# Keys' up-projection: the copy of a turned weight moves ahead of the split of the next weight chunk, two rotary heads behind the first copy

## What was changed

On ScalarE and VectorE the split of chunk 4 + u, which stood ahead of the copy of turned chunk u, now stands behind the copy of turned chunk u + 1. On VectorE the last two rotary heads go behind the first copy. On TensorE the wait for the rotary heads (q_step) moves from the end of u = 0 to the end of the matmuls of u = 2, ahead of the first product that writes the same PSUM bank.

```diff
 # ScalarE
             for u in range(8):
-                if u < 4:
-                    split(C_UK + 4 + u)
                 h = 2 * u
                 act.wait_ge(s.uk_turned, h + 1)
                 if u >= 4:
                     act.wait_ge(s.lq_done, (h - 8) // 4 + 1)
                 act.activation(ukT[:, h % 8, :], mis[0][:, :], ACT.Copy).then_inc(s.uk_even, 1)
+                if 1 <= u <= 4:
+                    split(C_UK + 3 + u)
                 if u >= 2:
                     (latent_queries if u % 2 else query_rows)((u - 2) // 2)
 # VectorE
-            rope(6)
-            rope(7)
             for u in range(8):
-                if u < 4:
-                    split(C_UK + 4 + u)
                 h = 2 * u + 1
                 dve.wait_ge(s.uk_turned, h + 1)
                 if u >= 4:
                     dve.wait_ge(s.lq_done, (h - 9) // 4 + 1)
                 dve.tensor_copy(ukT[:, h % 8, :], mis[1][:, :]).then_inc(s.uk_odd, 1)
+                if u == 0:
+                    rope(6)
+                    rope(7)
+                elif u <= 4:
+                    split(C_UK + 3 + u)
                 dve.wait_ge(s.chunk_used, C_UK + u + 1)
 # TensorE
                     rotate(6)
                     rotate(7)
-                    pe.wait_ge(s.q_step, 24)
                 elif u >= 2:
+                    if u == 2:
+                        pe.wait_ge(s.q_step, 24)
                     (turn_queries if u % 2 else query_rows)((u - 2) // 2)
```

## The computation

```python
def mla_query(xn, pos, w_dq, q_g, w_uq, w_uk):
    cq = rms_norm(xn @ w_dq, q_g)
    q = jnp.einsum('bsl,lhd->bshd', cq, w_uq)
    q_nope, q_rope = q[..., :NOPE_DIM], rope(q[..., NOPE_DIM:], pos)
    q_lat = jnp.einsum('bshd,chd->bshc', q_nope, w_uk)
    return q_lat, q_rope
...
sc = (jnp.einsum('bqhc,bkc->bhqk', ql, c)
      + jnp.einsum('bqhr,bkr->bhqk', qr, kr)) * ATTN_SCALE
```

## Where the time went without the edit

| What | Value |
|---|---|
| time, median of 3 runs (lowest to highest) | 2558.66 us (2558.02 to 2562.35) |
| profiled execution: own time, span | 2553.15 us, 2551.5 us |
| PE busy | 2456.7 us (96%) |
| DVE busy | 1586.5 us (62%) |
| ACT busy | 1106.9 us (43%) |
| mean granted TensorE clock | 0.989 of full speed |
| chain that ended last | PE 86%, DVE 8%, ACT 3%, issue 2% |

### Profiler output for the unedited kernel

The page is one execution under the profiler, slowest core; times in us unless marked ns, Lnnn a source line. Parts: engine busy times, 40 slices in busy tenths (PEclk is TensorE's granted clock), DMA queues, the critical chain, the costliest instruction groups (busy, mean ns, idle before and its releaser), DMA issues.

```text
span 2551.5 us, 53927 instructions
## 1 busy us (share of the span) xinstructions
PE 2456.7 (96%) x20287; PEld 2384.3 (93%) x20287; DVE 1586.5 (62%) x2707; ACT 1106.9 (43%) x1567; POOL 202.9 (8%) x331
## 2 busy tenths in 40 slices
PE   6999999999999999999888999999999999999998
PEld 5999999999999999999876767999999999999997
DVE  4888568664666556655764446477654666456655
ACT  4378444443344434444542334344343444334434
POOL 1010110000000000002032200210000000000011
PEclk9999999999999999999989999999999999999999
DMA  6554655565556555655443621545655565556552
GB/s 220 165 174 140 198 157 172 168 192 181 179 170 191 180 180 172 190 181 165 122 124 122 220 76 61 181 147 174 188 182 181 170 191 178 184 167 194 176 184 75
DMA packets 428659, 425.80 MB, mean 167 GB/s; under 512 B 29117, under 2 KB 416277, under 8 KB 428265
## 3 DMA queue, kind: packets, MB, share of 16 engines
q1 hardware_dynamic: 422872, 413.53, 51.9%
q0 software_dynamic: 5248, 8.16, 1.0%
q10 hardware_dynamic: 432, 2.66, 0.3%
HBM read 420.86 MB, written 3.95 MB: 166 GB/s over the span
## 4 chain that ended last, share of the span: by engine, by line
PE 86%; DVE 8%; ACT 3%; issue 2%; SPq 0%; DMA 0%; ACTq 0%; DVEq 0%; POOL 0%
PE acc L1805 26%; PE acc L1806 26%; PE acc L1807 26%; DVE lo L1165 2%; PE acc L2123 1%; DVE x L1443 1%; PE mis L2141 1%; PE mis L2219 1%; PE mis L2170 1%; PE mis L2218 1%; ACT hi L778 1%; PE mis L2022 0%; SPq L558 0%; DVE f L1438 0%; DVE lo L1176 0%
## 5 line engine op out<-in xcount | busy, mean ns | idle before, releaser
L1165 DVE TENSOR_TENSOR lo<-raw,hi 128x1024 fp32r<-128x1024 f32 x724 | 874.5, 1225 | 762.4 <-ACT hi L778 761.5
L778 ACT ACTIVATE hi<-raw 128x1024 fp32r<-128x1024 f32 x724 | 756.0, 1057 | 808.4 <-PE acc L1807 801.5
L1805 PE MATMUL acc<-xnh,hi 128*128 128x264 f32 x3552 | 1014.5, 286 | 21.1 <-DVE lo L1165 9.9
L1806 PE MATMUL acc<-xnl,hi 128*128 128x264 f32 x3552 | 1009.9, 284 | 0.0
L1807 PE MATMUL acc<-xnh,lo 128*128 128x264 f32 x3552 | 1009.4, 284 | 0.0
L1805 PEld LDWEIGHTS acc<-xnh,hi 128*128 128x128 f32 x3552 | 671.2, 189 | 22.9 <-issue 18.2
L1806 PEld LDWEIGHTS acc<-xnl,hi 128*128 128x128 f32 x3552 | 671.7, 189 | 0.4
L1807 PEld LDWEIGHTS acc<-xnh,lo 128*128 128x128 f32 x3552 | 669.9, 189 | 0.0
L1805 PE MATMUL acc<-hh,hi 128*128 128x264 f32 x2048 | 582.1, 284 | 0.0
L1806 PE MATMUL acc<-hl,hi 128*128 128x264 f32 x2048 | 581.0, 284 | 0.0
L1807 PE MATMUL acc<-hh,lo 128*128 128x264 f32 x2048 | 581.0, 284 | 0.0
(11 more groups left out here) (345 smaller groups left out, 2105.9 us busy)
## 6 DMA issues: line engine op xcount, KB each, us to landing
raw<-in_w_ffn_g SPq DMA_DIRECT2D x192, 512.0 KB, 4.5
raw<-in_w_ffn_u SPq DMA_DIRECT2D x192, 512.0 KB, 4.1
raw<-in_w_ffn_d SPq DMA_DIRECT2D x192, 512.0 KB, 3.5
raw<-in_w_rg_in SPq DMA_DIRECT2D x64, 512.0 KB, 5.3
raw<-in_w_rg_o SPq DMA_DIRECT2D x32, 512.0 KB, 3.6
raw<-in_w_mla_o SPq DMA_DIRECT2D x32, 512.0 KB, 3.4
cpage_h<-in_cache_kv_latent SPq DMA_DIRECT2D x48, 256.0 KB, 4.9
raw<-in_w_dkv SPq DMA_DIRECT2D x8, 512.0 KB, 3.9
```

The source lines that it names most:

```text
L778: act.activation(high_at(c, e)[:, :, 0:n], raw[:, c % RAW, :, 0:n], ACT.Copy).then_inc(s.hi_ready, 1)
L1165: dve.tensor_tensor(low_at(c, e)[:, :, 0:n], raw[:, c % RAW, :, 0:n], high_at(c, e)[:, :, 0:n].bitcast(F32), ALU.subtract).then_inc(s.lo_r ...
L1805: pe.matmul(out, wh, xh, start=start, stop=False)
L1806: pe.matmul(out, wh, xl, start=False, stop=False)
```

## A guess before measuring

The prediction took TensorE's waits for helper copies behind splits and rotary heads to bound the stage: 12.3 us freed less 0.8 us for VectorE gives 11.5 us, so 2558.7 - 11.5 = 2547.2 us, range 2543.5 to 2552.0 us.

## On the chip

The edit saved 0.7% of the run time.

The changed kernel takes 2541.3 us (median of 4, 2539.29 to 2546.61 us) against 2559.71 us before; the ratio is 0.993, with a 95% interval from 0.9913 to 0.9948.

The account below looks back on a forecast made before the run.

Parts of the forecast that it names:

- What bounds the stage: Keys' up-projection: the chain of waits runs through ScalarE's and VectorE's splits, copies and rotary heads, not TensorE's own work.
- That nothing new comes under TensorE, and the splits leave the path: Up-projection: copies go under their own chunk's matmuls, nothing new under TensorE; splits, three chunks ahead of use, leave the path.
- The sum for the stage: End of rotations to end of u = 4 matmuls: 29.2 us, 16.9 us without waits, so 12.3 us freed.
- The 0.8 us taken off for VectorE: At u = 1 VectorE still has rotary heads and a key copy ahead of the odd copy, costing 0.8 us.
- That what follows only moves up, so that 11.5 us reach the end: Sampled tokens' attention: TensorE-bound, pages requested relative to its progress, so the 11.5 us should reach the end.
- The base of the prediction: Whole kernel before the change: 2558.7 us, from which the forecast subtracted 11.5 us.
- The rival: Matmuls of u = 1 to 7: lower clock, 0.21 us each, adds 15.1 us, giving 2562.3 us; chance of slower 0.03.

## Review

### Why the prediction was wrong

**What bounds the stage: right.** The keys' up-projection works through eight weight chunks, u = 0 to 7. The prediction said that TensorE waits there for copies of turned weights, ahead of each turn (the transposes of a chunk's two heads), and that these copies stand, on ScalarE and VectorE, behind the split of the next chunk, and at the first chunk behind two rotary heads. In the trace before the change TensorE waits 9.3 us for them ahead of its turns, after it not at all.

**That nothing new comes under TensorE, and the splits leave the path: right.** After the change the turn of each chunk follows TensorE's own work at once, and no matmul of the stage waits for a split. With the splits moved alone the kernel was 7.4 us faster and its stage 8.3 us shorter; with the rotary heads moved alone it was 3.8 us faster and its stage 3.2 us shorter.

**The sum for the stage: near, in part by luck.** It had 29.2 us from the rotations to the end of chunk u = 4, 16.9 us without the waits, and so 12.3 us freed. The 29.2 us start too early: 1354.98 us is the end of the first head's rotations, TensorE ends the second's at 1355.41 us, so it was 28.7 us. After the change the stretch takes 16.4 us, not 16.9. The two errors of 0.4 and 0.5 us nearly cancel: 12.3 us left the stretch, and the whole stage is 12.1 to 12.3 us shorter. The 0.8 us taken off for VectorE did not appear: it copies the odd turn of u = 1 in time. The rows of VectorE in the timeline after the change (start us, us, engine, line, operation; L1655 is the copy of the odd turn, L1165 the subtraction of the split):

```profile
1355.27 0.68 DVE L1655 COPY ukT<-mis 128x512 f32<-128x512 f32 x1
...
1360.29 0.43 DVE L1637 TENSOR_TENSOR qr<-qr,rot 128x264 f32<-128x264 f32 x1
1360.64 0.75 DVE L1663 COPY kn<-acc 128x256 f32<-128x256 f32 x2
1361.31 0.68 DVE L1655 COPY ukT<-mis 128x512 f32<-128x512 f32 x1
1361.91 1.21 DVE L1165 TENSOR_TENSOR lo<-raw,hi 128x1024 fp32r<-128x1024 f32 x1
```

The copy ends at 1361.99 us; TensorE's next turn begins at 1362.20 us.

**That what follows only moves up, so that 11.5 us reach the end: this step failed.** The median fell by 18.4 us (18.7 us when both kernels ran again). The stage gave 12.1 us of it, and the attention behind it, whose work is the same, was 5.2 us shorter in the traced execution of after (2541.07 us) than in a usual one of before (2558.74 us). What differs there is the granted clock: over the attention TensorE spent 20.6 us at 1.2 GHz in that execution of before and 10.2 us in that of after. Work at the lower level takes nearly twice as long (two score matmuls of a head 1.15 instead of 0.63 us), so about half of the difference, 5.2 us as an estimate, is lost time. Over all eight traces the attention takes 305.2 to 313.2 us, and less half of its low-clock time 299.2 to 300.2 us. In every trace TensorE pauses behind the last pages three times, for 2.0 us (the last exponentials), 1.5 us (a split of the values' weights) and 2.1 us (ahead of the first scores by head), the clock falls around these pauses, and it comes back earlier or later.

This is a property of single executions, not of the attention's code. Of 41 executions of the kernel before, eight with a mean clock of 0.988 or 0.989 took 2552 to 2553 us and most others 2558 us or more; of 10 of the changed kernel, seven took 2539 to 2542 us and three about 2547 us. At equal mean clock (0.987, 0.988 or 0.989) the two are 10.6 to 14.2 us apart, about what the stage gave. The base of the prediction, 2558.7 us, thus held some 6 us lost to the lower clock, which most executions of the changed kernel avoid; the prediction gave that scatter no term.

Why most of them avoid it was asked with two delays. The changed kernel with 2.84 us of repeated matmuls at the end of the stage, and no pause ahead of its turns, took 2548.26 us, 8.6 us more; with 11.4 us of them it took 2556.88 us, 17.2 us more. So the loss can come back without the pauses that the change took away, and the moment at which the attention begins is the likely reason. That is not settled: the delays ran on another chip than the changed kernel, with 6 and 12 executions, and against the kernel before on the same chip the excess over the added work was 2.8 us in both, not 5.8. Why the changed kernel's executions fall into the quick group more often stays open.

The Trainium skill, page "TensorE: Matmul & The Clock Gate", Part 1, says that the monitor behind the clock runs on its own time and does not start anew with the kernel, so that one kernel shows different amounts of slow matmuls from one execution to the next. The traces agree that it varies so: two of the same changed kernel have the same stage of 42.1 us, and 305.2 and 311.1 us for the attention behind it.

**The rival: it did not occur.** It let the lower clock hold through the matmuls of u = 1 to 7, for 2562.3 us. After the change the matmuls of the stage run at 0.12 us each.

**The main cause of the outcome**, then: the copies of turned weights no longer wait behind splits and rotary heads, which takes 12.1 us of TensorE's stage of 54.2 us; the remainder of the 18.4 us is mainly the lower clock in the attention, which took 20.6 us of a usual execution of before and 10.2 us of one of after.

### What to carry to other kernels

In an in-order queue, put the short operation whose input is ready and whose output the busiest engine waits for ahead of the long one whose input that engine has yet to free; the long one loses nothing while its buffer is used three chunks later. The stretch of one trace less the work that is left in it gave the change of the stage well here (12.3 us forecast, 12.1 to 12.3 us measured, with two errors that nearly cancel), but a change of half a per cent must also be given a range for the clock behind it, taken from the scatter between executions of the kernel before. Compare executions at the same mean clock before looking for a second cause in the code; to 0.001 of clock this was good to about 2 us here.

### What was not expected of the hardware

How long TensorE stays at 1.2 GHz in work more than 80 us behind the stage differs between executions of one kernel: over the attention it was 10.2 us in one trace of the changed kernel and 23.8 us in the other. Two kernels whose page turns began within 0.1 us of each other, one with a pause of 2.7 us ahead and one without, had the same granted clock in three stretches of 20 us from 1480 us on (0.87, 0.76 and 0.86) and parted only later, from 1580 to 1600 us (0.83 with the pause, 1.00 without).

The lower clock need not fall on the matmuls right behind one pause; it can fall behind a later one. Of the two traces of the kernel before, one has it on the matmuls of u = 1, and the other, with the same pauses, some 40 us later on page turns (3.03 us for 16 of them instead of 1.90 us) that follow a wait of 1.9 us. That wait stands in both traces.
